# A causal mask added by VectorE in PSUM instead of by TensorE products with an identity

### What does this kernel compute?

```python
def one_block(args):
    i, q_i = args
    sc = jnp.einsum('bqhmd,bkhmd->bhmqk', q_i, k, preferred_element_type=jnp.float32) * scale
    q_pos = i * Q_BLOCK + jnp.arange(Q_BLOCK)
    mask = k_pos[None, :] <= q_pos[:, None]
    sc = jnp.where(mask, sc, -jnp.inf)
    w = diff_weights(sc, lam)            # softmax of score 1 minus lambda times softmax of score 2
    return jnp.einsum('bhqk,bkhv->bqhv', w.astype(v.dtype), v)
```

### Which lines change?

The identity products that add the mask are taken out of TensorE's `scores`; its semaphore is now raised by the last score product. In front of the maxima VectorE adds the float32 mask to the diagonal block of each of the two maps, in place in PSUM. All else stays.

```diff
@@ scores(h, i), TensorE
                 for x, y in ((0, 1), (1, 0), (0, 0)):
                     for m in range(2):
                         half = slice(HD * m, HD * m + HD)
-                        mm(S[:, m * SEQ + a:m * SEQ + a + n], qhl[x][half, i * P:(i + 1) * P], khl[y][half, a:a + n],
-                           start=(x == 0 and y == 1), stop=(x == 0 and y == 0), skip_group_check=True)
-            for m in range(2):
-                last = mm(S[:, m * SEQ + i * P:m * SEQ + L], identb[:, :], maskb[:, :], start=False, stop=True, skip_group_check=True)
+                        last = mm(S[:, m * SEQ + a:m * SEQ + a + n], qhl[x][half, i * P:(i + 1) * P], khl[y][half, a:a + n],
+                                  start=(x == 0 and y == 1), stop=(x == 0 and y == 0), skip_group_check=True)
             last.then_inc(s_ready.sem, 1)
@@ maxima(h, i), VectorE
         def maxima(h, i):
             L = (i + 1) * P
             s_ready.wait(dve, h, i)
+            for m in range(2):
+                diagonal = S[:, m * SEQ + i * P:m * SEQ + L]
+                V(TT(diagonal, diagonal, const("mask"), ALU.add))
             if i < 4:
```

### What did one profiled run look like?

One profiled execution on the slowest core, in us unless ns is written; L12 is line 12 of the kernel. 1 busy time (PEld: TensorE's weight loads), 2 busy tenths in 40 slices (PEclk: granted clock), 3 DMA queues, 4 the chain that ended last, 5 costly groups with the idle time before them and its releaser, 6 DMA issues.

```text
span 1386.4 us, 25433 instructions
## 1 busy us (share of the span) xinstructions
PE 1283.3 (93%) x9198; PEld 1112.6 (80%) x9198; DVE 994.3 (72%) x1500; ACT 739.0 (53%) x1323; POOL 130.8 (9%) x95
## 2 busy tenths in 40 slices
PE   4899999999999999999999987999389999999966
PEld 3798999999999999999999974877278887888832
DVE  2533457577585875858758567699869998999948
ACT  1344344454454544544544545422348998998825
POOL 1433200000000000000000000000011111111042
PEclk9699999999999999999999998999669999999988
DMA  9787443223342333423333343463187989555776
GB/s 325 245 274 250 131 121 102 79 83 92 91 117 69 86 100 90 117 59 88 103 94 102 97 131 106 144 214 137 76 300 252 357 308 372 197 193 181 282 254 200
DMA packets 210855, 229.41 MB, mean 165 GB/s; under 512 B 17942, under 2 KB 184666, under 8 KB 210619
## 3 DMA queue, kind: packets, MB, share of 16 engines
q1 hardware_dynamic: 195499, 173.33, 40.0%
q10 hardware_dynamic: 8280, 29.51, 5.5%
q0 software_dynamic: 6976, 25.23, 5.5%
HBM read 173.00 MB, written 46.79 MB: 159 GB/s over the span
## 4 chain that ended last, share of the span: by engine, by line
PE 73%; DVE 12%; ACT 4%; DMA 3%; issue 3%; SPq 3%; POOL 1%; ACTq 0%; DVEq 0%; POOLq 0%
PE AB L998 11%; PE AB L1002 11%; PE AB L999 11%; PE S L923 6%; PE S L925 6%; PE S L924 6%; PE S L1098 4%; ACT F L1506 3%; PE T L1124 2%; DMA F<-in_b_ada 2%; PE OB L923 2%; PE OB L924 1%; PE OB L925 1%; SPq L629 1%; ACT R L1506 1%
## 5 line engine op out<-in xcount | busy, mean ns | idle before, releaser
L1506 ACT ACTIVATE R<-F 128x1024 fp32r<-128x1024 f32 (+4 forms) x306 | 292.6, 1003 | 76.2 <-DVE F L2090 41.6
L998 PE MATMUL AB<-R 128*128 128x344 f32 x960 | 315.7, 333 | 1.2 <-ACT F L1506 1.2
L999 PE MATMUL AB<-R 128*128 128x344 f32 x960 | 304.2, 321 | 0.0
L923 PE MATMUL S<-R 128*128 128x512 f32 x480 | 192.3, 401 | 1.9 <-ACT F L1506 1.6
L925 PE MATMUL S<-R 128*128 128x512 f32 x480 | 188.1, 392 | 0.0
L924 PE MATMUL S<-R 128*128 128x512 f32 x480 | 187.9, 391 | 0.0
L998 PEld LDWEIGHTS AB<-R 128*128 128x128 f32 x960 | 181.4, 189 | 4.8 <-issue 4.6
L999 PEld LDWEIGHTS AB<-R 128*128 128x128 f32 x960 | 181.7, 189 | 1.7 <-issue 1.7
L1002 PE MATMUL AB<-R 128*128 128x344 f32 x960 | 171.6, 320 | 0.0
L1506 ACT ACTIVATE F<-AB 128x344 f32<-128x344 f32 (+3 forms) x129 | 59.1, 460 | 210.0 <-PE AB L1002 194.3
L1002 PEld LDWEIGHTS AB<-R 128*128 128x128 f32 x960 | 155.6, 188 | 0.0
(11 more groups left out here) (296 smaller groups left out, 2261.5 us busy)
## 6 DMA issues: line engine op xcount, KB each, us to landing
F<-in_w_ada SPq DMA_DIRECT2D x24, 1024.0 KB
F<-in_w_in SPq DMA_DIRECT2D x44, 512.0 KB, 4.2
F<-in_w_e_gate SPq DMA_DIRECT2D x16, 1024.0 KB, 7.2
F<-in_w_e_up SPq DMA_DIRECT2D x16, 1024.0 KB, 11.0
F<-in_w_e_down SPq DMA_DIRECT2D x16, 1024.0 KB, 8.8
y_d<-F ACTq DMA_DIRECT2D x32, 512.0 KB, 7.8
out<-F SPq DMA_DIRECT2D x24, 512.0 KB, 4.0
F<-F SPq DMA_DIRECT2D x192, 43.0 KB, 1.9
```

The source lines that it names most:

```text
L923: mm(out, w[0], m[1], start=start, stop=False)
L998: mm(bank[:, 0:PIECE], whl[b][0][:, k, :], x[1][:, k, :], start=(k == 0), stop=False)
L999: mm(bank[:, 0:PIECE], whl[b][0][:, k, :], x[0][:, k, :], start=False, stop=False)
L1506: return nc.scalar.activation(out, in_, func, **kw)
```

### How fast was the old version?

| what | value |
|---|---|
| time, median of 3 runs | 1387.39 us (1387.28 to 1391.54) |
| the profiled execution: its time, its span | 1388.23 us, 1386.4 us |
| PE busy | 1283.3 us (93%) |
| DVE busy | 994.3 us (72%) |
| ACT busy | 739.0 us (53%) |
| from 179 to 850 us (attention, 671 us): PE, DVE, ACT busy | 655.7, 463.2, 326.2 us |
| granted clock in that stretch, share of full speed | 0.99 |

### What was predicted before the run?

TensorE was taken to bound the attention stretch: 14.1 us of mask products removed, less 8 us of stalls at steps 6 and 7, gives 6 us gained, 1387.4 - 6 = 1381.4 us. Predicted 1381.5 us, range 1374 to 1391.

### Faster or slower?

The edit cost 1.1% of the run time.

| what | before | after |
|---|---|---|
| time, median | 1389.47 us | 1403.62 us (1402.32 to 1404.75, 4 runs) |
| ratio after / before, 95% interval | | 1.0112 (1.0096 to 1.0129) |
| profiled execution: time, span | 1388.23 us, 1386.4 us | 1402.59 us, 1400.8 us |
| from 179 to 850 us: PE busy, DVE busy | 655.7, 463.2 us | 641.8, 487.8 us |
| granted clock in that stretch | 0.99 | 1.00 |

The kernel became 1.1% slower, where a gain of 0.4% was forecast. The median of before now holds one more run than the median given ahead of the change, and that run was disturbed; the ratio goes by undisturbed runs. The two busy rows cover a fixed stretch of time, in which the slower kernel gets less work done.

A forecast was written before the change was run, and what follows sets the result against it.

The forecast's parts named there:

- TensorE sets the pace where the change acts: Attention stretch: the chain of waits from 440 to 535 us is nearly all TensorE.
- The pair of mask products is worth 0.22 us a step, 14.1 us: TensorE, each of 64 attention steps: removing the pair takes 0.22 us off the path, 14.1 us in all.
- Two additions take 0.62 us a step: VectorE, ahead of the maximum: two 128x128 additions with the hand-over cost 0.62 us a step, 40 us in all.
- Most waits of TensorE have room, and only steps 6 and 7 have not: Attention: VectorE's results come 0.4 us later; most TensorE waits have microseconds of room, two per head have not.
- the 1.0 us a head that all losses were put at: Stalls in steps 6 and 7, chunk split missing in some heads: 1.0 us lost a head, 8 us in all.
- Step 6 stalls by 0.7 us because the product's operand comes late: Step 6: the remainder of the turned weights has 0.6 us of room before TensorE's load; additions cause a 0.7 us stall.
- Step 7 grows its wait by 0.6 us where VectorE has a chunk of weights to split, which some heads have not: Step 7, heads with a weight chunk to split: TensorE's existing 0.15 us wait grows by about 0.6 us.
- The two foreseen stalls: Steps 6 and 7 of a head: stalls counted together at 1.0 us a head, 8 us in all.
- The net: Whole kernel: 14.1 us gained on TensorE less 8 us of stalls, 6 us gained, 1381.4 us.
- The strongest way to the other side: Attention: VectorE's in-order queue falls behind in most steps, each losing 0.32 and gaining 0.22 us; near 1394 us; slower 0.18.

### Why was the prediction wrong?

**The cause of the outcome.** Attention runs as 8 heads of 8 steps, and the start of a step is the start of its first score product. The changed kernel is 14 us slower (ratio 1.0112) because VectorE's two additions a step, 0.66 us, delay everything behind them in VectorE's and ScalarE's queues, and TensorE, which sets the pace, runs into that lateness at three places of a head: 1.30 us from step 4 to 5, 0.64 us from 6 to 7 and 0.48 us from 7 to the next head, 2.4 us together, against five transitions with 0.06 to 0.10 us gained. With VectorE's two operations put beside the untouched mask products, as maxima in place of additions, the kernel took 1412.8 us against 1387.2 us; with additions in steps 3 and 4 of a head alone 5.7 us more than before, in steps 5, 6 and 7 alone 8.6 us more, in heads 1 to 6 each at its own places only; in steps 0, 1, 2 and 5 the time stayed (1389.6 us, ratio 1.0013). The last head loses 2.3 us in the changed kernel, about 3.8 us at equal clock (an estimate: the trace before has 1.5 us of lower clock there); where in its queue these arise was not taken apart.

**TensorE sets the pace where the change acts: right for the kernel before.** Its share of the chain was 73%. The change itself moved it, to 55%, with VectorE at 23%.

**The pair of mask products is worth 0.22 us a step, 14.1 us: wrong, a term sized by the wrong reading.** The 0.22 us is the piece of the chain of waits that the pair was given, and that piece overlaps with its neighbours. What the pair took from TensorE, where it issues without waiting, was the distance between its neighbours' starts: the identity's weight load began at 480.84 us and the next at 480.91 us, 0.07 us. With the mask left out altogether the steps that don't stall got shorter by 0.07 to 0.13 us, and the kernel took 1378.4 us, 9.2 us less by the ratio. By the starts of the steps 5.8 us of that come from the first 56 steps, and 2.0 us from the last head, of which 1.5 us are a difference in clock and not the mask. In the changed kernel even of this only 2.8 us came back, as stalls swallow the rest. For the length of one product the Trainium skill, "TensorE: Matmul & The Clock Gate", section "Single matmul latency", gives (398 + N)/2.4 ns at full clock, an estimate of 219 ns at 128 columns. The shortest of the 128 mask products lasted 219 ns in the trace, which agrees, though the trace's ends of products are modelled.

**Two additions take 0.62 us a step: right.** 298 ns for one, 0.66 us from the first to the maximum. The forecast took 292 ns from a multiplication of the same shape.

**Most waits of TensorE have room, and only steps 6 and 7 have not: wrong, as step 4 was left out.** Of the eight steps five had room indeed. But no row ahead of the prediction showed step 4. There the merge of the head before makes VectorE reach the maximum 2.97 us after the score products begin, the operand for the next product was ready 0.34 us ahead of its weight load, and the lateness from the additions of steps 2, 3 and 4 arrives together, 1.58 us. That place alone costs 1.30 us in each of heads 1 to 6, more than the 1.0 us a head that all losses were put at. Head 0, which has no head before it to merge, loses nothing there.

**Step 6 stalls by 0.7 us because the product's operand comes late: right in size (0.64 us), wrong in its cause, so the size was luck.** The product with the values starts 4.34 us after the transposes, as before (4.29 us). The transposes themselves wait, 0.61 us, for the combination of step 5, in which VectorE makes the weights out of the two maps: the addition of step 5 delays its maximum, exponentials and combination. With additions in steps 0, 1, 2 and 5 and none in step 6, 0.5 us of this loss was still there.

**Step 7 grows its wait by 0.6 us where VectorE has a chunk of weights to split, which some heads have not: about right.** The product's wait grew from 0.15 to 0.40 us, and the next head starts 0.48 us later. Every head but the last has its chunk and its loss there. The two foreseen stalls together cost 7.8 us in heads 0 to 6, where 8 us were counted.

**The net.** By what the steps show, the losses are 6 x 2.4 us in heads 1 to 6 and 1.1 us in head 0, 15.5 us; the five gaining transitions of these seven heads give back 7 x 5 x 0.08 = 2.8 us; the last head adds 2.3 us. That is 15.0 us, and the starts of the steps give 15.1 us up to the last one. Against the forecast of 6 us gained, 21 us are missing: 11.3 us because the removal gave 2.8 us instead of 14.1 us, 7.8 us for step 4 of six heads, and 2.3 us for the last head.

**The strongest way to the other side** named slower, near 1394 us, by VectorE falling behind in most steps. The direction came true, the mechanism didn't: most steps still gained 0.06 to 0.10 us, and three places a head with little room collected what had added up.

### What carries over to other kernels?

Price work that is taken off an engine without waits by the distance between the starts of its neighbours, not by its length in the chain of waits. Before comparing two traces stretch by stretch, compare the granted clock of the stretch: here 3.5 us at the lower clock made 1.5 us of difference that looked like part of the change. Where work moves to an engine that feeds the busy one through queues, go through one whole period of the loop and list, for every wait of the busy engine, the room between the operand's end and its use; lateness adds up over steps until the other engine idles, and shows at the place with the least room, which may wait for something else than the piece that was made longer. Moving one operand forward in such a queue can pass the lateness on to the next, as it did here.

### What did the runs show of the hardware that was not expected?

- A pair of bf16 products of 128x128 with an identity, 0.22 us on the chain and 229 ns at the median for one, added 0.07 us between the weight loads of its neighbours, and 0.07 to 0.13 us to a step without stalls. Its weight loads took 98 ns at the median where float32 loads of the same shape took 188 ns. The Trainium skill, "TensorE: Matmul & The Clock Gate", section "Weight-path perf modes — Fast Weight Load (FWL) and DoubleRow", tells of a fast load for full 128-column weights that aren't float32, measured at about twice the speed; the trace agrees.
- Adding a mask from SBUF in place in PSUM took VectorE 298 ns for 128x128 float32, where a multiplication of the same shape within SBUF took 292 ns. By the Trainium skill, "VectorE: DVE Perf Modes", section "The perf-mode tier table (the rule you actually need)", a float32 addition of two tensors runs at the same rate from either memory; the trace agrees.
- The gain of the removal alone (7.8 us up to the last step) and the loss of the additions alone (19.9 us) don't sum to the changed kernel's 15.1 us; 3.1 us are missing. 1.5 us of them are the lower clock in the last head of the trace before, which stands in both differences. In the first 56 steps 0.6 us are missing, as a stall that sets the start of the next step swallows TensorE's gain. The other 1.0 us lies in the last head and stays open.
- The same work met the lower clock in one trace and not in the next: the last head's step 4 took 14.66 us before, with a granted clock of 0.52 for 3.5 us, and 13.12 us at full clock in the run with additions in steps 5, 6 and 7 alone, after the same wait of 1.79 us.
